# Low parts of expert weights on VectorE and GpSimd, and how rows are scaled before they are transposed

### What is the reference?

```python
def rms_norm(x, g):
    xf = x.astype(jnp.float32)
    y = xf * lax.rsqrt(jnp.mean(xf * xf, axis=-1, keepdims=True) + RMS_EPS)
    return (y * g.astype(jnp.float32)).astype(x.dtype)
...
def moe_swiglu(h, router_w, w1, w3, w2):
    ...
    logits = jnp.einsum('nd,de->ne', xt, router_w, preferred_element_type=jnp.float32)
    top_val, top_idx = lax.top_k(logits, TOP_K)
    gates = jax.nn.softmax(top_val, axis=-1)
    ...
    def expert_block(args):
        xb, e = args
        return (jax.nn.silu(xb @ w1[e]) * (xb @ w3[e])) @ w2[e]
    ...
        else:
            z = jax.nn.gelu(hn @ c_w_in[j], approximate=False)
            u, vv = jnp.split(z, 2, axis=-1)
            vv = layer_norm(vv, c_ln_g[j], c_ln_b[j])
            h = h + spatial_gating(u, vv, c_w_s[j], c_b_s[j]) @ c_w_out[j]
            h = h + moe_swiglu(rms_norm(h, ln_ffn[i]), router_w[j], moe_w1[j], moe_w3[j], moe_w2[j])
        gate = jax.nn.sigmoid(rms_norm(h, ln_ple[i]) @ ple_gate[i])
        h = h + gate * (p[i] @ ple_proj[i])
```

### What does the change do?

In the expert stage, 84 of 528 half slots (the first down half slot of all steps but some at the two ends) get their low part from GpSimd, with a semaphore of its own. The router's norm gain is loaded as rows and multiplied into the scaled rows, so that the gather needs no gain product and its high part is copied from PSUM directly; the gate-weighted selection matrix is made in the second pass alone. In a step that splits an expert's output, VectorE splits the half slots up to the second one first. All norms but the last scale whole rows on VectorE, and TensorE transposes them instead of multiplying by a diagonal. At the end of a branch, TensorE waits for each of its last half slots when it comes to it, not for all of them at the start.

```diff
--- before.py
+++ after.py
@@ -138,6 +138,19 @@
 
 
 STEPS = NE * J1
+
+
+def on_pool(m):
+
+    return 2 * W_MOE + 12 <= m < 2 * W_PLE1 - 12 and (m - 2 * W_MOE) % 6 == 2
+
+
+POOL_HALVES = [m for m in range(2 * SLOTS) if on_pool(m)]
+
+
+def dve_halves(m):
+
+    return m - sum(1 for p in POOL_HALVES if p < m)
 
 
 def up_slot(s):
@@ -284,6 +297,7 @@
         v_rows = arena[:, 2048:4096].rearrange("p (b n) -> p b n", b=QB)
         ln_g, ln_b = arena[:, 4096:5120], arena[:, 5120:6144]
         ws = arena[:, 6144:7168].rearrange("p (g t) -> p g t", g=8)
+        moe_gain = ln_b
 
         sel = arena[:, 0:256].rearrange("p (b c) -> p b c", b=QB)
         selg = arena[:, 256:512].rearrange("p (b c) -> p b c", b=QB)
@@ -317,7 +331,6 @@
         pickT = h_hi[:, 0, 256:512]
         probT = nc.alloc_sbuf_tensor_at("probT", [P, 2, 8, P], F32, offset=top_at)
         scratch = xT[:, :, :].rearrange("p k s -> p (k s)")
-        diag = ff[:, 2, 0:2 * P].rearrange("p (t s) -> p t s", t=QB)
         blk = scratch[:, 1024:1536].rearrange("p (v l n) -> p v l n", v=2, n=16)
 
         def half_buffer(m):
...
@@ -485,14 +498,19 @@
                 for q in range(start, end):
                     if q >= RING:
                         kind, n = ORDER[q - RING]
-                        sp.wait_ge({"work": lo_ready, "ada": folded}[kind], 2 * (n + 1))
+                        if kind == "ada":
+                            sp.wait_ge(folded, 2 * (n + 1))
+                        else:
+                            sp.wait_ge(lo_ready, dve_halves(2 * (n + 1)))
+                            if on_pool(2 * n) or on_pool(2 * n + 1):
+                                sp.wait_ge(pool_lo_ready, 2 * (n + 1) - dve_halves(2 * (n + 1)))
                     sp.dma_start(ring[:, q % RING, :], stream[q]).then_inc(landed[q % RING], 16)
 
...
@@ -509,7 +527,10 @@
         def _(pe):
             def half_slot(m, shape):
 
-                pe.wait_ge(lo_ready, m + 1)
+                if on_pool(m):
+                    pe.wait_ge(pool_lo_ready, m + 1 - dve_halves(m + 1))
+                else:
+                    pe.wait_ge(lo_ready, dve_halves(m + 1))
                 return [w.rearrange("p (k n) -> p k n", k=shape) for w in half_buffer(m)]
 
             def product(out_, lhs, rhs, start, stop):
@@ -531,27 +552,22 @@
                 def turn(t, f):
                     at = ps[:, 4 + f // 2, (f % 2) * S + t * P:(f % 2) * S + (t + 1) * P]
                     c = slice(f * P, (f + 1) * P)
-                    if k == 4:
-                        return pe.transpose(at, rows[:, t, c], ident)
-                    src = rows if k == 6 else resid
-                    return pe.matmul(at, src[:, t, c], diag[:, t, :], start=True, stop=True)
-
-                def scaled(t):
-                    if k == 4:
-                        pe.wait_ge(rows_scaled, t + 1)
-                    else:
-                        pe.wait_ge(diag_ready, 2 * NORM_AT[k] + t + 1)
+                    return pe.transpose(at, (resid if k == 6 else rows)[:, t, c], ident)
+
+                def scaled(n):
+                    pe.wait_ge(rows_scaled, 3 * k + n)
 
                 if k in (1, 6, 7, 9):
                     keep_warm(18, 2)
-                scaled(0)
+                scaled(1)
                 for f in range(4):
                     turn(0, f)
-                scaled(1)
+                scaled(2)
                 for f in range(KT):
                     if f == 4:
                         for late in range(4, KT):
                             turn(0, late)
+                        scaled(3)
                     last = turn(1, f)
                     if f % 2:
                         last.then_inc(rowsT_ready, 1)
@@ -600,9 +616,11 @@
 
             def last_rows(m, lhs, b0, start):
 
-                w = [half_slot(m + n, 1) for n in range(len(lhs))]
+                w = []
                 for t in range(QB):
                     for n in range(len(lhs)):
+                        if t == 0:
+                            w.append(half_slot(m + n, 1))
                         row_part(w[n], t, lhs[n], b0, start and n == 0, n == len(lhs) - 1)
                         if t == 1:
                             row_end[0].then_inc(half_done, 1)
@@ -1235,13 +1253,15 @@
                     if m % 2 == 0:
                         for slot in ada_before(m // 2):
                             fold(slot)
+                    split_at[0] = m + 1
+                    if on_pool(m):
+                        continue
                     dve.wait_ge(hi_ready, m + 1)
                     a = m % 2 * HALF
                     hi, lo = half_buffer(m)
                     q = PLACE["work", m // 2]
                     dve.tensor_tensor(lo, ring[:, q % RING, a:a + HALF], hi.bitcast(F32), ALU.subtract)\
                         .then_inc(lo_ready, 1)
-                    split_at[0] = m + 1
 
             def slots_done(n):
 
@@ -1299,15 +1319,22 @@
             def scale(k, t):
 
                 dve.wait_ge(root_ready, asked[t])
-                if k == 4:
-                    dve.tensor_scalar(rows[:, t, :], resid[:, t, :], stat[:, t:t + 1], None, ALU.mult)\
-                        .then_inc(rows_scaled, 1)
-                elif k == 10:
+                if k == 10:
                     dve.scalar_tensor_tensor(out=rows[:, t, :], in0=resid[:, t, :], scalar=stat[:, t:t + 1],
                                              in1=ln_g, op0=ALU.mult, op1=ALU.mult).then_inc(out_ready, 1)
                 else:
                     r = stat[:, 2 * t + 1:2 * t + 2] if k == 6 else stat[:, t:t + 1]
-                    dve.tensor_scalar(diag[:, t, :], ident, r, None, ALU.mult).then_inc(diag_ready, 1)
+                    src, dst = (rows, resid) if k == 6 else (resid, rows)
+                    if k == 4:
+                        dve.wait_ge(moe_gain_in, 16)
+                        for c in (slice(0, BANK), slice(BANK, D)):
+                            ins = dve.scalar_tensor_tensor(out=rows[:, t, c], in0=resid[:, t, c], scalar=r,
+                                                           in1=moe_gain[:, c], op0=ALU.mult, op1=ALU.mult)
+                            if (t, c.start) != (0, 0):
+                                ins.then_inc(rows_scaled, 1)
+                        return
+                    for c in [slice(0, D)] if t == 0 else [slice(0, BANK), slice(BANK, D)]:
+                        dve.tensor_scalar(dst[:, t, c], src[:, t, c], r, None, ALU.mult).then_inc(rows_scaled, 1)
 
             def norm(k, gain, shift=None, next_half=None, before=None, between=None):
 
@@ -1325,8 +1352,7 @@
                 if k == 4:
                     for b in range(4):
                         dve.wait_ge(rowsT_ready, 4 * k + b + 1)
-                        src = ps[:, 4 + b, :].rearrange("p (f s) -> p f s", f=2)
-                        dve.tensor_tensor(xT[:, 2 * b:2 * b + 2, :], src, bc(gain[:, 2 * b:2 * b + 2], S), ALU.mult)\
+                        dve.tensor_copy(xT[:, 2 * b:2 * b + 2, :].rearrange("p f s -> p (f s)"), ps[:, 4 + b, :])\
                             .then_inc(gained, 1)
                     return
 
@@ -1731,21 +1757,17 @@
                 e = slice(n, n + 1) if isinstance(n, int) else bass.ds(n, 1)
                 for t in range(QB):
                     pl = place[:, t, e]
-                    dve.tensor_scalar(sel[:, t, :], rank, pl, None, ALU.is_equal)
-                    ins = dve.tensor_scalar(selg[:, t, :], rank, pl, gate[:, t, e], ALU.is_equal, ALU.mult)
+                    ins = dve.tensor_scalar(sel[:, t, :], rank, pl, None, ALU.is_equal)
+                    if w is second_pass:
+                        ins = dve.tensor_scalar(selg[:, t, :], rank, pl, gate[:, t, e], ALU.is_equal, ALU.mult)
                 ins.then_inc(w.sel_ready, 1)
 
             def take(w, counts, c0=0):
 
-                for h in range(2):
-                    dve.wait_ge(w.gather_ready, counts[h])
-                    dve.tensor_tensor(xT[:, 4 * h:4 * h + 4, 0:P],
-                                      ps[:, 6 + h, :].rearrange("p (f c) -> p f c", f=4),
-                                      bc(gain(4)[:, 4 * h:4 * h + 4], P), ALU.mult).then_inc(w.gathered, 1)
                 for h in range(2):
                     dve.wait_ge(w.gathered_hi, counts[h])
                     f = slice(4 * h, 4 * h + 4)
-                    dve.tensor_tensor(x_lo[:, f, c0:c0 + P], xT[:, f, 0:P], x_hi[:, f, c0:c0 + P].bitcast(F32),
+                    dve.tensor_tensor(x_lo[:, f, c0:c0 + P], ps[:, 6 + h, :].rearrange("p (f c) -> p f c", f=4), x_hi[:, f, c0:c0 + P].bitcast(F32),
                                       ALU.subtract).then_inc(w.gathered_lo, 1)
 
             def moe_lo(s):
@@ -1774,9 +1796,10 @@
                 e, j = s // J1, s % J1
                 n = up_slot(s)
                 if s >= 1:
+                    if j == 1 and e >= 1:
+                        split_to(reach(2 * n + 1))
```

(28 more changed lines are left out.)

### Where does the old version spend its time?

One profiled execution on the slowest core, in us unless ns is written; L12 is line 12 of the kernel. 1 busy time (PEld: TensorE's weight loads), 2 busy tenths in 40 slices (PEclk: granted clock), 3 DMA queues, 4 the chain that ended last, 5 costly groups with the idle time before them and its releaser, 6 DMA issues.

```text
span 2144.7 us, 28118 instructions
## 1 busy us (share of the span) xinstructions
PE 1989.4 (93%) x11190; PEld 1714.1 (80%) x11190; DVE 1595.2 (74%) x2014; ACT 1192.9 (56%) x1638; POOL 27.9 (1%) x32
## 2 busy tenths in 40 slices
PE   7879999976999999999999999898899999989998
PEld 7859998865878787878787777688789988868997
DVE  4657887455988989898989899568568984746555
ACT  4334334433877777777777778456444445634443
POOL 0000000000000000000000000000000000000000
PEclk9989999898999999999999999899999999989999
DMA  7416886432988888888888899433148973214551
GB/s 284 157 59 237 345 334 242 167 116 90 365 330 341 326 335 334 326 340 333 333 338 332 330 342 349 184 119 117 41 168 337 351 283 137 101 38 148 190 183 60
DMA packets 71263, 511.52 MB, mean 239 GB/s; under 512 B 8146, under 2 KB 8530, under 8 KB 9682
## 3 DMA queue, kind: packets, MB, share of 16 engines
q1 hardware_dynamic: 69536, 504.40, 62.4%
q10 hardware_dynamic: 1588, 5.24, 0.7%
HBM read 508.56 MB, written 1.05 MB: 238 GB/s over the span
## 4 chain that ended last, share of the span: by engine, by line
PE 79%; DVE 13%; ACT 5%; issue 2%; POOL 1%; DMA 0%; ACTq 0%; POOLq 0%; SPq 0%; DVEq 0%
PE ps L517 23%; PE ps L519 23%; PE ps L518 22%; DVE w_lo L1242 6%; ACT w_hi L2001 3%; PE ps L537 2%; PE ps L875 1%; PE ps L722 1%; PE ps L526 1%; PE ps L674 1%; PE ps L688 1%; PE ps L893 1%; PE ps L780 1%; ACT score L2109 1%; DVE arena L1228 1%
## 5 line engine op out<-in xcount | busy, mean ns | idle before, releaser
L1242 DVE TENSOR_TENSOR w_lo<-ring,w_hi 128x1024 fp32r<-128x1024 f32 x862 | 1043.2, 1222 | 373.3 <-ACT w_hi L2001 347.4
L2001 ACT ACTIVATE w_hi<-ring 128x1024 fp32r<-128x1024 f32 x862 | 909.9, 1060 | 704.9 <-PE ps L519 697.8
L517 PE MATMUL ps<-w_hi,x_hi 128*128 128x512 f32 (+1 forms) x1072 | 416.9, 391 | 29.1 <-DVE w_lo L1242 20.1
L519 PE MATMUL ps<-w_hi,x_lo 128*128 128x512 f32 (+1 forms) x1072 | 408.4, 383 | 0.0
L518 PE MATMUL ps<-w_lo,x_hi 128*128 128x512 f32 (+1 forms) x1072 | 407.9, 383 | 0.0
L517 PE MATMUL ps<-x_hi,w_hi 128*128 128x256 f32 x1248 | 357.9, 287 | 4.4 <-DVE x_lo L1351 3.8
L518 PE MATMUL ps<-x_lo,w_hi 128*128 128x256 f32 x1248 | 354.5, 284 | 0.0
L519 PE MATMUL ps<-x_hi,w_lo 128*128 128x256 f32 x1248 | 354.4, 284 | 0.0
L517 PE MATMUL ps<-w_hi,h_hi 128*128 128x512 f32 (+1 forms) x716 | 286.0, 399 | 23.0 <-DVE h_lo L1755 18.6
L518 PE MATMUL ps<-w_lo,h_hi 128*128 128x512 f32 (+1 forms) x716 | 279.4, 390 | 0.0
L519 PE MATMUL ps<-w_hi,h_lo 128*128 128x512 f32 (+1 forms) x716 | 279.2, 390 | 0.0
(11 more groups left out here) (266 smaller groups left out, 1490.6 us busy)
## 6 DMA issues: line engine op xcount, KB each, us to landing
ring<-in_stream SPq DMA_DIRECT2D x479, 1024.0 KB, 4.9
con<-in_consts ACTq DMA_DIRECT2D x1, 2048.0 KB, 21.6
resid<-in_x SPq DMA_DIRECT2D x1, 1024.0 KB, 6.3
arena<-in_ln_rows ACTq DMA_DIRECT2D x2, 512.0 KB, 4.5
arena<-in_fin_row ACTq DMA_DIRECT2D x2, 512.0 KB, 3.5
out<-rows SPq DMA_DIRECT2D x2, 512.0 KB, 2.6
arena<-in_w_s ACTq DMA_DIRECT2D x1, 512.0 KB, 5.7
con<-in_consts ACTq DMA_DIRECT2D x1, 237.0 KB, 4.1
```

Of the source, the lines that this page charges most:

```text
L517: pe.matmul(out_, lhs[0], rhs[0], start=start, stop=False)
L519: return pe.matmul(out_, lhs[1], rhs[0], start=False, stop=stop)
L1242: dve.tensor_tensor(lo, ring[:, q % RING, a:a + HALF], hi.bitcast(F32), ALU.subtract)\
L2001: act.activation(half_buffer(m)[0], ring[:, q % RING, a:a + HALF], ACT.Copy).then_inc(hi_ready, 1)
```

### How long did it take before?

| | before |
|---|---|
| time, median of 3 runs (lowest to highest) | 2150.4 us (2150.29 to 2153.49) |
| the profiled execution: time, span | 2146.43 us, 2144.7 us |
| TensorE busy over the span | 1989.4 us (93%) |
| VectorE busy | 1595.2 us (74%) |
| ScalarE busy | 1192.9 us (56%) |
| GpSimd busy | 27.9 us (1%), 32 instructions |
| 570 to 1340 us, inside the experts, of 770 us: TensorE, VectorE, ScalarE busy | 744.85, 691.15, 579.57 us |
| the same stretch: granted TensorE clock, DMA share, GB/s | 1.00, 0.89, 336 |

### Faster or slower?

The kernel now needs 0.78% more time.

The changed kernel takes 2169.27 us (median of 4, 2165.46 to 2170.68) against 2151.94 us before; the ratio is 1.0078, 95% interval 1.0060 to 1.0095: slower by 0.8%.

What follows compares the result with a forecast made beforehand. TensorE was taken to set the expert stage's pace, with VectorE close behind. 2150 - 20 (expert waits) - 5 (waits per half slot) + 3 (scaling whole rows) = 2128 us, 8 in 10 between 2108 and 2186.

Steps and rivals of the forecast that it cites:

- One low part fewer per step: Expert stage: the change takes 84 of 528 low parts from VectorE, about one per 9.34 us step; 20 us expected back.
- the 28 us: Expert stage: TensorE's waits for low parts over the whole stage, some 28 us, called the most it can give.
- 26.1 us: Expert stage, 570 to 1350 us: TensorE's waits, 7.4 us for low parts of weights and 18.7 for hidden rows.
- an estimated 2.2 to 2.8 us: Expert stage: length of GpSimd's two-input subtraction, its latency hidden behind four products of the earlier half slots.
- this rival: Expert stage: SBUF subtractions of VectorE and GpSimd take turns, 80 us lost, about half swallowed; near 2185 us; chance a third.
- Waits per half slot: Branch ends: the first product can start earlier, an estimated 5 us gained.
- whole scaled rows: Norms: scaling whole rows instead of a 128-column diagonal gives about 3 us back, a cost.
- The second term: Norms: the cost of about 3 us for scaling whole rows instead of a 128-column diagonal.
- The gather without gain products: Expert stage: the change takes the gather's gain products from VectorE, 8 x 681 ns in 400 us.
- the relief: Expert stage: VectorE loses 84 low parts and the gather's gain products; 20 of 28 us expected back.

### Why was the prediction wrong: the held subtraction?

The main cause: GpSimd's subtraction and VectorE's, each of which reads two tensors from SBUF, take turns in this kernel. One waits for the other, and in the changed kernel the held one stands ahead of the low part of the hidden rows, for which TensorE waits before the down product of each step. With the 84 low parts back on VectorE and all other edits kept, the kernel took 2106.19 us in place of 2169.27, and one expert 101.85 us in place of 108.7; with GpSimd only writing zeros for 2.9 us each, and reading nothing, 2104.64 us and VectorE's subtractions at 1224 ns in place of 1436. With GpSimd's subtractions kept, but the low part of the hidden rows made ahead of the held one, the kernel took 2096.11 us.

The prediction was 2128 us, faster; the kernel is slower, at 2169.27 against 2151.94 us. Step by step:

- One low part fewer per step was to take VectorE's load off, so that 20 of the 28 us for which TensorE waits come back. This step failed. VectorE saved 1222 ns per step and lost 1060 ns on the mean to the held subtraction, so its load fell by 0.16 us in a step of over 9. And load was the smaller part of what TensorE waited for. With GpSimd's reads away VectorE had 84 subtractions fewer, at 1224 ns each, and the expert stage took 844.7 us against 849.7 with all low parts on VectorE (the kernel 1.6 us less, within the spread of its executions). The larger part was the order. VectorE does its work in program order, and the hidden rows stood behind a subtraction whose input comes late; in one step VectorE stood 1.50 us for it. Moving them ahead of it, with all low parts on VectorE, took the expert stage from 849.7 to 828.7 us, the kernel from 2106.19 to 2088.28 us and one expert from 101.85 to 98.85 us.
- The 28 us were called the most that the expert part can give. They were not: 828.7 us is 33.4 us less than the 862.1 of the kernel before. The figure counted waits of TensorE's matmuls alone, and scaled them up from 26.1 us, although over the whole stage they come to 26.0. TensorE's weight loads waited in the same stage too, 37.2 us for the hidden rows and 9.0 us for low parts of weights.
- GpSimd's subtraction was to take an estimated 2.2 to 2.8 us, with its latency hidden. This held: 2.41 us at the median, 2.51 us on the mean, and TensorE stood next to nothing for that low part. The size was luck. It was put a little above the 2180 ns of GpSimd's one masking operation of 1024 columns with one input, and that operation was itself held: it started together with a subtraction of VectorE. In the changed kernel it started ahead of one and took 1.10 us, and VectorE's subtraction took 1.51 us in place of 1.22. VectorE's and GpSimd's timelines of the kernel before, then of the changed one:

```profile
415.00 1.23 DVE L1242 TENSOR_TENSOR w_lo<-ring,w_hi 128x1024 fp32r<-128x1024 f32 x1 [1.49 <-ACT w_hi L2001]
415.00 2.18 POOL L2414 TENSOR_SCALAR_AFFINE_SELECT arena<-arena 128x1024 f32<-128x1024 f32 x1 [17.42 <-DMA arena<-in_w_s]
```
```profile
402.85 1.10 POOL L2440 TENSOR_SCALAR_AFFINE_SELECT arena<-arena 128x1024 f32<-128x1024 f32 x1 [13.13 <-DMA arena<-in_w_s]
403.51 1.51 DVE L1263 TENSOR_TENSOR w_lo<-ring,w_hi 128x1024 fp32r<-128x1024 f32 x1 [1.50 <-ACT w_hi L2024]
```

- VectorE and GpSimd may have to take turns; this rival had a chance of a third and a time of 2185 us. The turns came true, and the chance was too small. The Trainium skill states it (SBUF — State Buffer, "Who interferes with whom"): a VectorE instruction with two SBUF inputs contends with a GpSimd one that reads SBUF, not with one that only writes it. Both halves agree with this case: 2.17 us for a held subtraction where 1.22 is its length, and 1224 ns beside GpSimd's clears. The price put on the rival did not come true. It let VectorE wait 2180 ns per step and so lose 0.96 us net, 80 us in all, of which its idle time swallows about half. VectorE waited 1060 ns, less than the 1222 it saved, and the loss of about 61 us came mostly by the wait of the hidden rows behind the held subtraction: with these rows ahead of it, the offload cost 7.8 us (there each of GpSimd's subtractions also cost VectorE less, 0.60 us). That 2185 us lies near the measured time is luck.
- The prediction found no row that shows GpSimd at work beside these subtractions. That was a misreading, and it cost the right answer. The masking operation of 2180 ns was such a row. GpSimd's roots were others, averaged over two lengths: they are small operations of the same kind, with two SBUF inputs, 0.55 us alone. Beside a subtraction of VectorE six of them took 1.46 or 1.47 us. GpSimd's and VectorE's timelines of the kernel before:

```profile
1360.11 0.55 POOL L2399 TENSOR_TENSOR stat<-stat,neghalf 128x1 f32<-128x1 f32 x1 [858.42 <-DVE stat L1286]
1361.32 1.46 POOL L2399 TENSOR_TENSOR stat<-stat,neghalf 128x1 f32<-128x1 f32 x1 [0.66 <-DVE stat L1291]
```
```profile
1361.16 1.22 DVE L1242 TENSOR_TENSOR w_lo<-ring,w_hi 128x1024 fp32r<-128x1024 f32 x1
```

  The second root starts 0.16 us behind VectorE's subtraction and ends 0.40 us behind its end, 0.91 us late. The same operation at two lengths, 0.55 and 1.46 us, was the sign to look for.
- Waits per half slot were to give 5 us and whole scaled rows to cost 3, elsewhere. No row stood behind either figure. The direction of the sum held and its size was too small: outside the experts the changed kernel is 23.4 us shorter. In its trace TensorE's direct waits for low parts of weights outside the experts fall from 14.1 us (7 waits) to 2.5 us (1 wait), 11.6 us of it. The second term had the wrong sign: TensorE's waits for scaled rows, or for diagonals before, rise there from 25.9 to 32.8 us, but it is busy with transposing for 27.1 us in place of 48.9, with 144 matmuls in place of 288. These are readings of two traces; no run split the gain between the two edits.
- The gather without gain products was counted into the relief. It was not priced alone, nor was it run alone. With all low parts on VectorE the expert stage is 849.7 us against 862.1 before, so the other edits in the stage, the gather among them, are worth 12.4 us.

### What carries over to other kernels?

Before work moves from VectorE to GpSimd, look in the old trace for any GpSimd instruction of one shape that shows two lengths, and at what VectorE ran beside the longer one; here 0.55 and 1.46 us. A single long one deserves the same look: the 2180 ns taken for GpSimd's speed were 1.10 us of work and the rest a wait. Where both engines' operations read two SBUF tensors, GpSimd took 1.06 us back from VectorE for 1.22 us saved. And where an engine is called late, look first at what stands ahead of the awaited result in its program order: one moved call gave 18 us without any work taken away, and with it the offload still cost 7.8 us.

### What did the runs show of the hardware?

A held VectorE instruction shows in the profile as a longer busy time, not as idle time: 2.17 us where 1.22 us is its length, with its end 1.08 us behind GpSimd's. The holding goes both ways: GpSimd's root took 1.46 us in place of 0.55 behind VectorE's subtraction, and ended 0.40 us behind its end. It needs no second input on GpSimd's side: the masking operation, which reads one tensor, ended 0.95 us behind VectorE's subtraction (1.10 is its length), and where it had started first, VectorE's ended 1.07 us behind it. In all four pairs the held one ended only 0.14 to 0.15 us less than its whole length behind the other, so it hardly ran beside it. One pair shows no holding: a root of 0.55 us at 1765.34 us of the kernel before, with VectorE's subtraction 0.24 us behind it at its usual 1.22 us. GpSimd's clears of 128 x 1024 float32 took 954 ns and held nothing: VectorE's subtractions stayed at 1224 ns beside them.
